# Dilated attention, groups two and three: both key units ahead of the two transpositions of probabilities

## The edit

In TensorE's loop, where `SU[g] == 1` (groups two and three), the second key unit moves ahead of the first head's transposition, and the two heads' transpositions follow each other. Group one keeps its order. The lists of the other engines stay as they are.

```diff
                 project("k", p + 2, 0)
+                if SU[g] == 1:
+                    project("k", p + 2, 1)
                 if 1 <= p <= 8:
                     outputs(0, p - 1, 1)
                 if p in HAND:
                     hand_back(*HAND[p])
                 turn(g, j, 0, 0)
-                project("k", p + 2, 1)
+                if SU[g] == 2:
+                    project("k", p + 2, 1)
                 turn(g, j, 0, 1)
                 values(va)
```

## The computation

```python
def dilated_mixer(h, pos, w_in, g_q, g_k, rel_bias, w_o):
    B, S, _ = h.shape
    proj = (h @ w_in).reshape(B, S, N_DIL_GROUPS, 3, DIL_HEADS, DIL_HEAD_DIM)
    outs, lses = [], []
    for gi, (window, dilation) in enumerate(DIL_GROUPS):
        q = rms_norm(proj[:, :, gi, 0], g_q[gi])
        k = rms_norm(proj[:, :, gi, 1], g_k[gi])
        v = proj[:, :, gi, 2]
        table = rel_bias[:, gi * DIL_HEADS:(gi + 1) * DIL_HEADS]
        o, lse = dilated_group(q, k, v, pos, table, window, dilation)
        outs.append(o)
        lses.append(lse)
    o_all = jnp.stack(outs, axis=0)
    wts = jax.nn.softmax(jnp.stack(lses, axis=0), axis=0)
    o = jnp.einsum('gbsh,gbshd->bshd', wts.astype(o_all.dtype), o_all)
    return o.reshape(B, S, DIL_HEADS * DIL_HEAD_DIM) @ w_o
```

## Baseline

| | |
|---|---|
| time, median of three | 3317.59 us |
| time of the profiled execution | 3322.03 us |
| its span | 3320.0 us |
| TensorE matmuls, busy over the span | 3168.6 us (95%) |
| VectorE / ScalarE / GpSimd, busy over the span | 57% / 38% / 39% |
| stretch 1000 to 1130 us (end of group one, group two): TensorE busy | 127.72 of 130 us, granted clock 1.00 |
| stretch 1130 to 1290 us: TensorE busy | 147.92 of 160 us, granted clock 0.97 |
| stretch 1290 to 1400 us (group three): TensorE busy | 107.57 of 110 us, granted clock 1.00 |

### One profiled run, no edit

One profiled execution on the slowest core, in us unless ns is written; L12 is line 12 of the kernel. 1 busy time (PEld: TensorE's weight loads), 2 busy tenths in 40 slices (PEclk: granted clock), 3 DMA queues, 4 the chain that ended last, 5 costly groups with the idle time before them and its releaser, 6 DMA issues.

```text
span 3320.0 us, 61870 instructions
## 1 busy us (share of the span) xinstructions
PE 3168.6 (95%) x24916; PEld 2434.4 (73%) x24916; DVE 1907.2 (57%) x2433; ACT 1252.3 (38%) x2222; POOL 1286.1 (39%) x734
## 2 busy tenths in 40 slices
PE   6999899999999989999999998888999999999999
PEld 3466688887767767788887876666688888488887
DVE  6377465564464555655555685555467555753444
ACT  4455421224555555531223533333322224242223
POOL 0145244445646544344444332000255444044444
PEclk9999999999999999999999999899999999999999
DMA  8142254443434333245443221000155443023332
GB/s 316 52 127 84 71 190 147 175 171 107 108 81 125 114 87 96 76 162 173 162 166 107 77 72 43 10 14 20 44 200 187 133 162 105 15 89 95 100 96 89
DMA packets 284683, 369.20 MB, mean 111 GB/s; under 512 B 63368, under 2 KB 212396, under 8 KB 274220
## 3 DMA queue, kind: packets, MB, share of 16 engines
q1 hardware_dynamic: 280106, 355.22, 33.6%
q10 hardware_dynamic: 4354, 10.83, 0.8%
HBM read 353.39 MB, written 12.58 MB: 110 GB/s over the span
## 4 chain that ended last, share of the span: by engine, by line
PE 65%; issue 13%; DVE 8%; POOL 6%; DVEq 3%; ACT 2%; DMA 1%; SPq 0%; ACTq 0%; POOLq 0%
PE ps L578 10%; PE ps L579 10%; PE ps L582 10%; POOL w_lo L566 5%; PE ps L2153 2%; PE ps L2154 2%; PE ps L2155 2%; PE ps L1403 2%; PE ps L1309 1%; PE ps L2183 1%; PE ps L2184 1%; PE ps L2185 1%; DMA bias<-big 1%; PE ps L2193 1%; PE ps L1415 1%
## 5 line engine op out<-in xcount | busy, mean ns | idle before, releaser
L566 POOL TENSOR_TENSOR w_lo<-w_raw,w_hi 128x1024 fp32r<-128x1024 f32 x288 | 716.2, 2487 | 986.0 <-ACT w_hi L557 986.0
L578 PE MATMUL ps<-h_hi,w_hi 128*128 128x512 f32 x2304 | 900.1, 391 | 10.7 <-DVE h_lo L988 3.7
L579 PE MATMUL ps<-h_hi,w_lo 128*128 128x512 f32 x2304 | 898.2, 390 | 0.0
L582 PE MATMUL ps<-h_lo,w_hi 128*128 128x512 f32 x2304 | 822.1, 390 | 0.0
L557 ACT ACTIVATE w_hi<-w_raw 128x1024 fp32r<-128x1024 f32 x288 | 305.5, 1061 | 1065.0 <-PE ps L582 1056.4
L578 PEld LDWEIGHTS ps<-h_hi,w_hi 128*128 128x128 f32 x2304 | 433.5, 188 | 106.3 <-POOL w_lo L566 7.7
L582 PEld LDWEIGHTS ps<-h_lo,w_hi 128*128 128x128 f32 x2304 | 433.5, 188 | 90.4
L579 PEld LDWEIGHTS ps<-h_hi,w_lo 128*128 128x128 f32 x2304 | 433.6, 188 | 89.5
L2077 POOL TENSOR_TENSOR w_lo<-w_raw,w_hi 128x512 fp32r<-128x512 f32 x208 | 270.8, 1313 | 322.0 <-ACT w_hi L2346 318.1
L988 DVE TENSOR_TENSOR h_lo<-big,h_hi 128x512 fp32r<-128x512 f32 x100 | 243.1, 2431 | 228.0 <-ACT h_hi L557 227.9
L741 DVE SCALAR_TENSOR_TENSOR big<-yT,cond,big 128x2048 f32<-128x2048 f32 x63 | 177.6, 2819 | 84.8 <-DMA yT<-in_ada_w 84.5
(11 more groups left out here) (561 smaller groups left out, 5233.1 us busy)
## 6 DMA issues: line engine op xcount, KB each, us to landing
w_raw<-in_mlp_w SPq DMA_DIRECT2D x128, 512.0 KB, 3.6
yT<-in_ada_w SPq DMA_DIRECT2D x56, 1024.0 KB, 5.8
w_raw<-in_dil_w_in SPq DMA_DIRECT2D x192, 256.0 KB, 3.0
w_raw<-in_ffn_w_up SPq DMA_DIRECT2D x176, 256.0 KB, 3.0
w_raw<-in_ffn_w_down SPq DMA_DIRECT2D x44, 512.0 KB, 3.5
h_free<-in_ada_w SPq DMA_DIRECT2D x18, 1024.0 KB, 5.0
w_raw<-in_ab_w_in SPq DMA_DIRECT2D x70, 256.0 KB, 2.9
yT<-in_ada_w SPq DMA_DIRECT2D x32, 512.0 KB, 6.1
```

What stands on the lines that cost most here:

```text
L566: self.nc.gpsimd.tensor_tensor(self.w_lo[:, s, :], self.w_raw[:, s, :], self.w_hi[:, s, :].bitcast(F32), ALU.subtract).then_inc(sg["w_spli ...
L578: self.nc.tensor.matmul(out, w_hi, h_hi, start=start, stop=False)
L579: self.nc.tensor.matmul(out, w_lo, h_hi, start=False, stop=False)
L582: return self.nc.tensor.matmul(out, self.w_hi[:, s, lo:lo + P], self.h_lo[:, h, :], start=False, stop=stop)
```

## Forecast, written ahead of the run

The prediction took TensorE to bound the stage. Gains of 10 us against losses of 19 were put at about 8 us more, so 3325 us, range 3316 to 3333.

## Measured

The kernel needs nearly the same time, 0.43% more.

The kernel with the change takes 3331.94 us (median of 10 runs, 3324.56 to 3339.77), the kernel before 3318.02 us (median of 10, 3306.34 to 3325.43). The ratio is 1.0043 with a 95% interval of 1.0031 to 1.0055, so the change costs between 10.3 and 18.2 us. It is slower, as forecast, and by more than the forecast of about 8 us; 3331.94 lies just inside the upper end of the stated range, 3333.

A forecast was written before the change was run, and what follows sets the result against it.

The forecast's parts named there:

- That TensorE bounds the stage: TensorE is busy for 127.72 of 130 us (1000 to 1130) and 107.57 of 110 (1290 to 1400), so added idling is lost time.
- The price of the new wait: Second transposition waits for VectorE's copy out of the shared bank: 1.1 us in each of 16 pairs, 18 us in all.
- Pair 14: Its 2.33 us wait stays, as the key unit waits for low parts until 1189.73; the transposition coming after loses 1 us.
- The gains: 10 us in all, including waits of 1.14, 1.14 and 2.41 us for the first head's exponentials that go away.
- short waits: Estimated gain of 3 to 4 us from short waits and fewer switches between transpositions and matmuls.
- that clock term: 1.5 us gained because the half-speed transposition at 1221.39, taking 1.11 us, follows a wait that now goes.
- no other engine would be so late that it mattered: No other engine is so late that it would absorb the difference between gains of 10 us and losses of 19.
- The strongest way to the other side: VectorE empties the bank sooner and the clock stays at 2.4 GHz around pairs 14 to 16: some 10 us back, about 3310.

## Looking back

### Why the prediction was right or wrong

**The main cause.** Forecast were about 3325 us, 8 more than before, with a range of 3316 to 3333; measured were 3331.94 against 3318.02. The direction was right, and the time is inside the range by 1 us. The change is slower because both heads' transpositions go through one PSUM bank, and with nothing between them TensorE stands still while VectorE copies the first out: 16 waits of 0.87 to 0.89 us, 14.0 us in all, where the waits for exponentials that it removed were 7.8 us (2.3 of them came back in pair 14 as a longer wait for low parts). The second transposition starts 1.50 us after the first instead of about 0.44 when it has a bank of its own, so the wait costs 1.06 us. With the second head moved to another bank, and the new order kept, the stage (from the first scores of pair 8 to the last output matmul of pair 23) fell from 394.89 to 386.45 us, while the same second bank in the old order changed nothing that can be measured (ratio 0.9995, 0.998 to 1.001). With the second bank and pairs 14, 22 and 23 back in the old order it was 378.86 us, 4.9 less than before the change.

**That TensorE bounds the stage** was right. Its waits in the stage grew by 11.9 us, the stage by 11.1 us.

**The price of the new wait**, 1.1 us in each of 16 pairs from the duration of the copy and the two hand-overs around it, was right: with the second bank 1.06 to 1.10 us came back in eight pairs. In six others less came back, and pairs 22 and 23 became longer still.

**Pair 14**, forecast not to win its 2.33 us because the key unit itself waits for low parts, was right. That unit starts 13.05 us after the pair's scores before and 13.06 us after the change. The pair became 1.85 us longer; forecast were 1.1 for the bank and 1 for the transposition that had stood in the wait.

**The gains**, forecast at 10 us, were nearly right. The 13 pairs other than 14, 22 and 23 are together 4.5 us longer; 13 bank waits of 1.06 are 13.8 us, so 9.3 us were won against them. Of these, pairs 10, 12 and 15 won 1.4, 1.2 and 4.0; the other ten won 2.7 together, where 3 to 4 were guessed for short waits. Pair 15 alone became 2.9 us shorter. Its wait of 2.41 us is gone, and with it the fall of the clock behind it, where matmuls had started 0.43 us apart instead of 0.23. Yet that clock term, forecast at 1.5 us, isn't firm: with the old order and a second bank the same transposition waited 2.48 us and everything behind it ran at full speed, so that the pair took 30.39 us instead of 31.70:

```profile
1222.88 0.66 PE L2224 MATMUL ps<-c_ident,tmp 128*128 128x128 f32 x4 [2.48 <-ACT tmp L2389]
```

That the clock fell in the execution from which the forecast was made, and so could be won back, was in part luck.

**The step that failed** is that no other engine would be so late that it mattered. It named the absorption of a loss only and overlooked the new waits that VectorE's list brings, 3.2 us in pairs 22 and 23. In pairs 22 and 23 the units around the transpositions belong to the output projection, and each needs a low part that VectorE makes in program order. In pair 22 the one for the unit behind the transpositions stands in VectorE's list after the copy of the first head and the scaling of the queries. In the old order the second key unit covered these; in the new one the first transposition comes one unit later, VectorE idles 3.60 us before its copy, and then TensorE waits 1.43 us for the low part. Timeline after, pair 22:

```profile
1387.77 0.60 PE L2220 MATMUL ps<-c_ident,tmp 128*128 128x128 f32 x4
1388.40 0.69 DVE L2596 COPY tmp<-ps 128x512 f32<-128x512 f32 x1 [3.60 <-PE ps L2220]
1388.73 1.27 POOL L2077 TENSOR_TENSOR w_lo<-w_raw,w_hi 128x512 fp32r<-128x512 f32 x1 [0.17 <-ACT w_hi L2349]
1389.01 1.54 DVE L2502 SCALAR_TENSOR_TENSOR big<-big,small,rs 128x512 f32<-128x512 f32 x1
1389.24 0.63 PE L2220 MATMUL ps<-c_ident,tmp 128*128 128x128 f32 x4 [0.87 <-DVE tmp L2596]
1390.47 0.68 DVE L2572 TENSOR_TENSOR h_lo<-hT,h_hi 128x512 fp32r<-128x512 f32 x1
...
1391.29 0.47 PE L2131 MATMUL ps<-h_hi,w_hi 128*128 128x512 f32 x1 [1.43 <-DVE h_lo L2572]
```

The second unit that now stands ahead of the transpositions waits for its low part too, 1.18 us in pair 22 and 1.17 in pair 23 where it was 0.29 in both, as no transposition fills the time any more. These two pairs took 4.75 us more, where the forecast had them like the others at about 2. With these two pairs put back in the old order, both took what they had taken before (14.98 and 41.49 us) and the stage was 390.07 us, 4.8 less. So beyond the 2.2 us forecast for them these two pairs cost 2.6 us, which is most of the gap between the 8 us forecast and the 11.1 us measured in the stage. The forecast's own rounded terms, 19 us lost and 10 won, give 9.

**The strongest way to the other side**, that VectorE would empty the bank sooner and the clock would stay up, giving back 10 us, did not come: the copy started 0.66 us after the transposition and took 0.69, as before, and the clock gave back 1.6 us or less in pair 15 (mean granted clock 0.95 before, 1.00 after). In pair 14 the mean granted clock was 0.91 before and after: most of the 12 matmuls behind the wait for low parts started 0.43 us apart in both.

**What stays open.** The medians of the timed runs are 13.9 us apart and the stage shows 11.1. The interval, 10.3 to 18.2 us, holds both, so a further cost outside the stage is neither shown nor excluded.

### What to carry to other kernels

Before two producers into one buffer are put next to each other, add up the consumer's hand-over: start-up, copy and release, here 1.50 us from one transposition's start to the next. Work between them that hides this is worth more here than a shorter wait ahead of them, unless the second has a buffer of its own. And when a step moves later on the engine that bounds the kernel, read the list of the engine that answers it: whatever stands there behind the answer, here the low parts of the output projection, comes later too.

### What was not expected of the hardware

VectorE's scaling of the queries (128x512, two inputs from SBUF) takes 0.74 to 0.75 us alone and took 1.83, 1.54 and 1.53 us in pair 13, pair 22 and in pair 22 with the second bank, each time with a GpSimd instruction of two inputs running in the same stretch: a subtraction in pair 22, the addition of a mask to the bias in pair 13. In pair 22 its later place in the new order puts it there. The kernel before has one such place too, a scaling of keys, 1.48 us at 1154.91. Where the GpSimd instruction began only during the scaling (1226.81 and 1226.37, pair 15 after), the scaling took 0.74 us. The Trainium skill, page "SBUF — State Buffer", section "Who interferes with whom", says that a VectorE instruction with two inputs from SBUF contends with a GpSimd instruction that reads SBUF; these rows agree, though no run here took the GpSimd instruction away to prove it. It is a part of why the low part came late in pair 22, as it stands behind this scaling in VectorE's list.

A wait of TensorE of 2.49 us, with one of 1.19 us some four microseconds ahead of it, was followed by a granted clock of 0.60 over 4.3 us, and 1.6 us were lost on 12 matmuls; after the same kind of wait of 1.43 us in the change alone the matmuls ran at full speed, 0.23 us apart. So taking away one wait (the bank's) let another grow, and the clock fell behind it in the one execution that was profiled. The length of one wait doesn't settle it: behind 2.33 and 2.41 us in pairs 14 and 15 of the kernel before the transposition took 1.12 and 1.11 us, at half speed, and behind 2.32 and 2.48 us in the same places of the old order with the second bank 0.65 and 0.66 us, at full speed. The Trainium skill, page "TensorE: Matmul & The Clock Gate", section "What's actually happening", gives the clock two levels, 1.2 and 2.4 GHz, and lets idleness lower it; the matmuls' starts, 0.43 and 0.23 us apart, are about a factor of two and agree.
